# Expert matrices laid out in pairs and loaded by 4 MB transfers, dense weights laid out by partition

### Which function is being tuned?

```python
def expert_block(args):
    xb, e = args
    return (jax.nn.silu(xb @ w_gate[e]) * (xb @ w_up[e])) @ w_down[e]
...
for i in range(DEPTH):          # 2 layers
    mix = attention(h, ...)     # dense weights: in, out, shared k/v, q
    h = layer_norm(ALPHA * h + mix, ln_g[i, 0], ln_b[i, 0])
    ffn = hier_moe(h, ..., w_gate[i], w_up[i], w_down[i])   # [32, 1024, 512] x2, [32, 512, 1024]
    h = layer_norm(ALPHA * h + ffn, ln_g[i, 1], ln_b[i, 1])
    ple = (p[i] @ w_ple[i]) * jax.nn.sigmoid(h @ w_ple_gate[i])
    h = layer_norm(ALPHA * h + ple, ln_g[i, 2], ln_b[i, 2])
```

### Which lines change?

On the host, gate, up and down matrices are interleaved two by two, so that one partition's rows of two experts lie side by side (32 KB), and a load of two neighbouring slots is one transfer of 4 MB. Loads stay single for the quarters of the first and last group, for the positions 8 to 15 of each layer, and where a pair would pass the end of the ring. A pair is issued once both of its slots are free. The quarters come from copies of their own, `w_gate_first` and `w_down_last`, and the dense weights from arrays in which each partition's values (16 KB; 10 KB for the index weights) are contiguous. Before, a quarter's rows were 4 KB long, the dense ones 2 KB, the index ones 1.3 KB. Semaphore counts go by the number of loads that a slot has had. No computation is changed.

```diff
@@ -56,6 +56,7 @@
 SLOT = 4096
 MORE_SLOTS = 8
 PAIR = 2 * GCH
+TOGETHER = 2
 assert PAIR % MORE_SLOTS == 0 and NGRP % 2 == 0
 
 Q0, K0, V0 = 0, D, D + KV
@@ -64,10 +65,11 @@
 IW0 = IK0 + IDX_DIM
 A_COLS = IW0 + IDX_HEADS
 IDXW = A_COLS - IQ0
-
-
+DENSE = 14
+
+
     with ExitStack() as ctx:
         def sb(name, shape, dt=F32):
             return ctx.enter_context(nc.sbuf_tensor(name, shape, dt))
@@ -220,14 +222,8 @@
 
 
 
-        def cols(w, c0, n):
-            return w[:, c0:c0 + n].rearrange("(k p) n -> p k n", p=P), KC, n
-
-        dense = [cols(w_in_a[0], IQ0, IDXW), cols(w_in_a[0], K0, 2 * KV), cols(w_in_a[0], Q0, 512),
-                 cols(w_in_a[0], Q0 + 512, 512), cols(w_o_a[0], 0, 512), cols(w_o_a[0], 512, 512),
-                 cols(w_pg[0], 0, 512), cols(w_pg[0], 512, 512), cols(w_kv, 0, 2 * KV), cols(w_q_b[0], 0, 512),
-                 cols(w_q_b[0], 512, 512), cols(w_o_b[0], 0, 512), cols(w_o_b[0], 512, 512),
-                 cols(w_pg[1], 0, 512), cols(w_pg[1], 512, 512)]
+        dense = [(w_index[:, :].rearrange("p (k n) -> p k n", k=KC), KC, IDXW)]
+        dense += [(w_dense[j, :, :].rearrange("p (k n) -> p k n", k=KC), KC, SLOT // KC) for j in range(DENSE)]
         A_IDX = 0
         W_KV, W_Q, W_O, W_PG = (1, 8), (2, 9), (4, 11), (6, 13)
         K_BANK = (6, 4)
@@ -241,6 +237,35 @@
         assert len(dense) - BEFORE[1] <= SLOTS
         ple_w = hT[:, :, :].rearrange("p k t -> p (k t)").rearrange("p (c n) -> p c n", c=PC)
 
+        def expert_loads():
+
+            loads, c = [], 0
+            while c < NGRP * GCH:
+                quarters = c < GATE_CHUNKS or c >= NGRP * GCH - DOWN_CHUNKS
+                one = quarters or abs(c - SLOTS) < GATE_CHUNKS or c % TOGETHER
+                n = 1 if one else TOGETHER
+                loads.append((c, n))
+                c += n
+            return loads
+
+        LOAD_OF, arrivals = {}, [0] * SLOTS
+
+        def load_units(layer):
+
+            for c, n in expert_loads():
+                slot = (main[layer].turn + c) % SLOTS
+                yield from [(c, n)] if slot + n <= SLOTS else [(c + i, 1) for i in range(n)]
+
+        position = 0
+        while position < len(STREAM):
+            kind, i = STREAM[position]
+            for c, n in [(0, 1)] if kind == "dense" else load_units(kind):
+                slot = position % SLOTS
+                arrivals[slot] += 1
+                for at_ in range(position, position + n):
+                    LOAD_OF[at_] = (slot, arrivals[slot])
+                position += n
+
         def dense_slot(j):
             return ring[:, DENSE_AT[j] % SLOTS, 0:dense[j][1] * dense[j][2]].rearrange("p (k n) -> p k n", n=dense[j][2])
 
@@ -248,7 +273,8 @@
             landed_here(eng, DENSE_AT[j])
 
         def landed_here(eng, position):
-            eng.wait_ge(landed[position % SLOTS], 16 * (position // SLOTS + 1))
+            slot, loads = LOAD_OF[position]
+            eng.wait_ge(landed[slot], 16 * loads)
 
         def ln_col(n, k, c):
             return cols_ln[:, n, k, c:c + 1]
@@ -349,19 +375,22 @@
             def load_dense(j):
                 sp.dma_start(dense_slot(j), dense[j][0]).then_inc(landed[DENSE_AT[j] % SLOTS], 16)
 
-            def load_expert(S, layer, first_group, c, place=MIDDLE):
+            def load_expert(S, layer, first_group, c, place=MIDDLE, n=1):
 
                 kind, j = divmod(c % GCH, LANES)
                 w, rows_each = (w_gate, w_up, w_down)[kind], ROWS_OF[kind]
-                e0 = (first_group + c // GCH) * LANES
-                slot = ring[:, (S.turn + c) % S.slots, :]
+                pair0 = (first_group + c // GCH) * (LANES // TOGETHER)
+                s = (S.turn + c) % S.slots
                 if in_quarters(kind, place):
-                    each = rows_each // LANES
-                    src = w[layer, e0:e0 + LANES, :, :].rearrange("e (p r) f -> p e r f", r=rows_each)
-                    src, slot = src[:, :, j * each:(j + 1) * each, :], slot.rearrange("p (e r f) -> p e r f", e=LANES, r=each)
+                    src = (w_gate_first, None, w_down_last)[kind][layer, j, :, :]
+                    slot = ring[:, s, :]
+                elif n == TOGETHER:
+                    src = w[layer, pair0 + j // TOGETHER, :, :, :].rearrange("p e f -> p (e f)")
+                    slot = ring[:, s:s + n, :].rearrange("p n f -> p (n f)")
                 else:
-                    src = w[layer, bass.ds(e0 + j, 1), :, :].rearrange("e (p r) f -> p (e r f)", r=rows_each)
-                sp.dma_start(slot, src).then_inc(S.landed[(S.turn + c) % S.slots], 16)
+                    src = w[layer, bass.ds(pair0 + j // TOGETHER, 1), :, j % TOGETHER, :].rearrange("q p f -> p (q f)")
+                    slot = ring[:, s, :]
+                sp.dma_start(slot, src).then_inc(S.landed[s], 16)
 
             def slot_free(position):
 
@@ -385,10 +414,12 @@
             for layer in range(DEPTH):
                 S, M = main[layer], more[layer]
                 start = BEFORE[layer] + layer * NGRP * GCH
-                for c in range(NGRP * GCH):
-                    if c == SLOTS:
+                units = list(load_units(layer))
+                behind_first = next(c for c, _ in units if c >= SLOTS)
+                for c, n in units:
+                    if c == behind_first:
                         sp.wait_ge(router_dot, TB * layer + TB)
-                        sp.dma_start(ple_w, w_ple[layer].rearrange("(k p) n -> p k n", p=P)).then_inc(small_in, 16)
+                        sp.dma_start(ple_w, w_ple[layer].rearrange("p (k n) -> p k n", k=PC)).then_inc(small_in, 16)
                     if c == (NGRP - 1) * GCH:
                         sp.wait_ge(max_ready, layer + 1)
                         top = sp.value_load(most[0:1, 0:1], min_val=0, max_val=T)
@@ -401,8 +432,9 @@
                                         sp.wait_ge(M.used, r * (NGRP * GCH) + i * PAIR + (m + 1))
                                         load_expert(M, layer, i * 2, m)
                             sp.wait_ge(M.used, MORE_SLOTS + (ROUNDS - 1) * NGRP * GCH)
-                    slot_free(start + c)
-                    load_expert(S, layer, 0, c, FIRST if c < GCH else LAST if c >= (NGRP - 1) * GCH else MIDDLE)
+                    for i in range(n):
+                        slot_free(start + c + i)
+                    load_expert(S, layer, 0, c, FIRST if c < GCH else LAST if c >= (NGRP - 1) * GCH else MIDDLE, n)
 
                 for j in range(BEFORE[layer], BEFORE[layer + 1]):
 
@@ -1387,7 +1419,7 @@
                             turn(event + 2, 2, 1)
 
 
 
 
 def kernel(**inputs):
@@ -1405,6 +1437,22 @@
     of_event = np.concatenate([by_rows[:, :, :1], by_chunks[:, :, 1:]], axis=2).reshape(P, 3 * DEPTH, 2, KC)
     inputs["ln_cols"] = np.concatenate([of_event, by_chunks[:, :, 0]], axis=1)
     inputs["b_router"] = np.concatenate([inputs["b_router_group"], inputs["b_router_expert"]], axis=1)[None]
+    def by_partition(w, c0, n):
+        return w[:, c0:c0 + n].reshape(KC, P, n).transpose(1, 0, 2).reshape(P, KC * n)
+
+    a, o_a, q_b, o_b, pg = (inputs[name] for name in ("w_in_a", "w_o_a", "w_q_b", "w_o_b", "w_ple_gate"))
+    inputs["w_index"] = by_partition(a[0], IQ0, IDXW)
+    blocks = [(a[0], K0), (a[0], Q0), (a[0], Q0 + 512), (o_a[0], 0), (o_a[0], 512), (pg[0], 0), (pg[0], 512),
+              (inputs["w_kv_shared"], 0), (q_b[0], 0), (q_b[0], 512), (o_b[0], 0), (o_b[0], 512), (pg[1], 0), (pg[1], 512)]
+    inputs["w_dense"] = np.stack([by_partition(w, c0, SLOT // KC) for w, c0 in blocks])
+    inputs["w_ple"] = inputs["w_ple"].reshape(DEPTH, PC, P, D).transpose(0, 2, 1, 3).reshape(DEPTH, P, PC * D)
+    gate = inputs["w_gate"].reshape(DEPTH, NE, P, LANES, SLOT // LANES)[:, :LANES]
+    inputs["w_gate_first"] = gate.transpose(0, 3, 2, 1, 4).reshape(DEPTH, LANES, P, SLOT)
+    down = inputs["w_down"].reshape(DEPTH, NE, P, LANES, SLOT // LANES)[:, NE - LANES:]
+    inputs["w_down_last"] = down.transpose(0, 3, 2, 1, 4).reshape(DEPTH, LANES, P, SLOT)
+    for name in ("w_gate", "w_up", "w_down"):
+        w = inputs[name].reshape(DEPTH, NE // TOGETHER, TOGETHER, P, SLOT)
+        inputs[name] = w.transpose(0, 1, 3, 2, 4)
     arrays, args = {}, []
     for name in INPUTS:
         a = np.ascontiguousarray(inputs[name])
```

More of the change, by code:

```diff
@@ L66, with trunk @@
 IDXW = A_COLS - IQ0
-def trunk(nc, x, p, w_in_a, w_o_a, w_kv, w_q_b, w_o_b, w_router, b_router,
-          w_gate, w_up, w_down, w_ple, w_pg, ln_g, ln_b, ln_cols, out):
+DENSE = 14
+def trunk(nc, x, p, w_index, w_dense, w_router, b_router,
+          w_gate, w_up, w_down, w_gate_first, w_down_last, w_ple, ln_g, ln_b, ln_cols, out):
     with ExitStack() as ctx:
@@ L1387, in _ @@
                             turn(event + 2, 2, 1)
-INPUTS = ["x", "p", "w_in_a", "w_o_a", "w_kv_shared", "w_q_b", "w_o_b", "w_router", "b_router", "w_gate", "w_up", "w_down", "w_ple", "w_ple_gate", "ln_g", "ln_b", "ln_cols"]
```

(1 more changed line is left out.)

### What did one profiled run look like?

The page is one execution under the profiler, slowest core; times in us unless marked ns, Lnnn a source line. Parts: engine busy times, 40 slices in busy tenths (PEclk is TensorE's granted clock), DMA queues, the critical chain, the costliest instruction groups (busy, mean ns, idle before and its releaser), DMA issues.

```text
span 1157.6 us, 11865 instructions
## 1 busy us (share of the span) xinstructions
PE 909.7 (79%) x5070; PEld 402.1 (35%) x5070; DVE 271.8 (23%) x706; ACT 181.5 (16%) x418; POOL 22.8 (2%) x34
## 2 busy tenths in 40 slices
PE   8999976676767676688999998686766676766996
PEld 6865331222122222132488553131312122211333
DVE  4744311001010101010734361010101010101056
ACT  2233210101010101010324241010101001100121
POOL 0001000000000000000200100000000000000011
PEclk9999998889798989789999999888888878887998
DMA  9984899999999999999994189999999999999951
GB/s 353 406 352 162 357 428 427 429 428 427 427 427 428 427 427 428 427 421 401 386 416 188 61 311 427 429 427 427 429 427 427 430 427 427 429 427 424 415 225 37
DMA packets 52076, 439.32 MB, mean 380 GB/s; under 512 B 3890, under 2 KB 5554, under 8 KB 29490
## 3 DMA queue, kind: packets, MB, share of 16 engines
q1 hardware_dynamic: 50514, 436.86, 90.8%
q10 hardware_dynamic: 1120, 1.57, 0.4%
q0 software_dynamic: 384, 0.05, 0.0%
HBM read 437.42 MB, written 1.05 MB: 379 GB/s over the span
## 4 chain that ended last, share of the span: by engine, by line
DMA 51%; PE 44%; DVE 3%; SPq 1%; issue 1%; ACT 0%; DVEq 0%
DMA ring<-in_w_down 18%; DMA ring<-in_w_gate 16%; DMA ring<-in_w_up 15%; PE bank L1282 13%; PE bank L1062 7%; PE bank L1070 6%; PE bank L1320 6%; PE bank L1181 5%; PE bank L1268 3%; PE bank L1155 1%; SPq L364 1%; PE bank L1172 1%; DMA ring<-in_w_in_a 1%; DVE acc L936 1%; PE bank L1218 1%
## 5 line engine op out<-in xcount | busy, mean ns | idle before, releaser
L1282 PE MATMUL bank<-ring,scratch 128*32 128x512 f32 x2048 | 305.3, 666 | 106.9 <-DMA ring<-in_w_up 67.1
L1320 PE MATMUL bank<-ring,scratch 128*32 128x512 f32 x1024 | 172.7, 715 | 80.5 <-DMA ring<-in_w_down 69.7
L1282 PEld LDWEIGHTS bank<-ring,scratch 128*32 128x32 f32 x2048 | 70.5, 119 | 299.2 <-issue 153.5
L1320 PEld LDWEIGHTS bank<-ring,scratch 128*32 128x32 f32 x1024 | 37.9, 127 | 203.2 <-DMA ring<-in_w_down 101.7
L936 DVE TENSOR_TENSOR acc<-acc,bank 128x512 f32<-128x512 f32 x60 | 39.5, 677 | 283.5 <-PE bank L1352 283.5
L1268 PE MATMUL bank<-scratch,h 128*128 128x128 f32 x512 | 71.6, 289 | 26.4 <-DVE acc L936 19.1
L1268 PEld LDWEIGHTS bank<-scratch,h 128*128 128x128 f32 x512 | 62.9, 197 | 61.1 <-issue 57.6
L1062 PE MATMUL bank<-hT,ring 128*128 128x256 f32 (+2 forms) x464 | 83.2, 336 | 0.9 <-DMA ring<-in_w_in_a 0.9
L553 ACT ACTIVATE scratch<-bank,cols_ln 128x128 f32<-128x128 f32 x128 | 51.7, 454 | 200.7 <-PE bank L1268 199.3
L1062 PEld LDWEIGHTS bank<-hT,ring 128*128 128x128 f32 (+1 forms) x464 | 72.6, 189 | 9.6 <-ACT hT L463 1.5
L1070 PE MATMUL bank<-ring,hT 128*128 128x512 f32 (+1 forms) x208 | 70.5, 495 | 0.4 <-ACT hT L472 0.4
(11 more groups left out here) (155 smaller groups left out, 538.8 us busy)
## 6 DMA issues: line engine op xcount, KB each, us to landing
ring<-in_w_gate SPq DMA_DIRECT2D x64, 2048.0 KB, 31.8
ring<-in_w_up SPq DMA_DIRECT2D x64, 2048.0 KB, 35.3
ring<-in_w_down SPq DMA_DIRECT2D x64, 2048.0 KB, 35.9
ring<-in_w_ple_gate SPq DMA_DIRECT2D x4, 2048.0 KB, 24.0
ring<-in_w_in_a SPq DMA_DIRECT2D x3, 2048.0 KB, 17.3
ring<-in_w_o_a SPq DMA_DIRECT2D x2, 2048.0 KB, 21.2
ring<-in_w_q_b SPq DMA_DIRECT2D x2, 2048.0 KB, 20.0
ring<-in_w_o_b SPq DMA_DIRECT2D x2, 2048.0 KB, 20.9
```

The costliest lines, as they stand in the source:

```text
L1282: ins = mm(o[lane, :], xgT[:, k, lane], expert_row(S, first_slot, kind, quarters, e, k), start=(k == 0), stop=(k == GATE_ROWS - 1))
L1320: return mm(bank[4 + half_][lane, :], midT[:, k, lane], expert_row(S, c, DOWN, in_quarters(DOWN, place), e, k)[:, half_ * 512:(half_ + 1) ...
```

### How long did it take before?

| | value |
|---|---|
| median of 3 runs | 1159.26 us (1158.64 to 1159.7) |
| the profiled execution's own time | 1159.76 us |
| span of its profile | 1157.6 us |
| PE (matmul) busy | 909.7 us, 79% |
| DVE, ACT busy | 271.8 us, 181.5 us |
| read from HBM | 437.42 MB, 379 GB/s over the span |
| packets of the DMA engines | 52076, of them 29490 under 8 KB |
| chain that ended last | DMA 51%, PE 44%, DVE 3% |

### What happened to the run time?

The edit hardly moved the run time (-0.16%).

The changed kernel takes 1157.11 us (median of 20 runs, 1154.59 to 1161.21), the kernel before in the same rounds 1159.16 us (20 runs). The ratio is 0.9984, 95% interval 0.9978 to 0.999: 2 us faster, about 0.16%, where 8.3 us were forecast. The span of the profiled execution is 1155.3 us instead of 1157.6.

The account below looks back on a forecast made before the run. The prediction took weight transfers at 427 to 428 GB/s to bound both expert stages. It summed 1159.3 - 3.0 (quarters) - 5.0 (pairs) - 0.3 (index weights) = 1151.0 us, 8 times in 10 between 1146.5 and 1157.

Parts of the forecast that it names:

- What bounds the kernel: Both expert stages, about 118 to 545 us and again to 1110: weight transfers at 427 to 428 GB/s; attention and gates unchanged.
- The quarters' longer rows: Last group's quarters in each layer, rows of 16 KB instead of 4 KB: 1.5 us saved per layer, 3.0 in all.
- the index weights, 0.3: Index weights land sooner, but TensorE's wait for them was only 0.95 us: 0.3 us saved.
- the dense weights' too: Dense loads other than the index weights run ahead of need, so their longer rows save nothing.
- The pairs, 5 us: Expert loads behind the ring's first end: 69 pairs as 4 MB transfers save 5 to 8.5 us, taken as 5.
- the rows' price: DMA cost per row, 9 to 15 ns; 4 rows fewer per engine and load give 37 to 62 ns.
- A pair queues up to one load less: Pairs wait for two free slots: up to 4.9 us less queued, but awaited transfers had 23 to 30 us to go.
- The strongest way to slower: Rows of 32 KB cut into short packets: 138 loads cost 37 us more, kernel about 1193 us; slower at 0.06.
- The sum, 1151.0 us: Whole kernel: 1159.3 less 3.0 for quarters, 5.0 for pairs and 0.3 for index weights.

### Why was the prediction wrong?

The main cause of the small gain: the change made the weight stream about 8 us shorter, and a 256 KB load of the side input p, on another queue, became late by it. p shares the DMA engines with the weights row by row; with weight rows of 32 KB it took 27.1 us in layer 0 instead of 17.1, TensorE stood 9.3 us, and the stage's last products began at 547.9 us, at TensorE's own pace and 8 us past the last landing of weights (539.8). With p in rows of 2 KB, so with half as many turns, the changed kernel took 1150.8 us; with only the last group's weights back in rows of 16 KB it took 1150.6 us; as it is, 1157.1 us.

- **What bounds the kernel** (the weight stream in both expert stages, attention and gates unchanged): right for layer 1, whose end still hangs on the down weights, and right before the change. The forecast took it to stay true in layer 0, and this step failed. The kernel before asked for p at 517.2 us and had it at 514.7, a slack of only 2.5 us, and the forecast looked at no load but the weights'.
- **The quarters' longer rows, 3.0 us, and the index weights, 0.3:** right in size for the sum, not tried one by one. With all loads single but every new layout in place (the dense weights' too, forecast at nothing) the kernel took 1155.4 us against 1159.0, 3.7 us less. The last products of layer 0 began 1.8 us earlier (543.6 against 545.4) and those of layer 1 4.2 us earlier (1105.7 against 1109.9). The rate over the quarters went from 404 to 427 GB/s in that kernel.
- **The pairs, 5 us (5 to 8.5 by the rows' price):** right in size. Pairs are worth 4.6 us (1155.4 without them, 1150.8 with them and p in time). The price per row behind it, 9 to 15 ns, is about 10 ns by the trace: one row of 32 KB has a median of 1.216 us, two of 16 KB take 1.226 us. 69 pairs save 8 rows each on every engine, 69 x 8 x 10 ns = 5.5 us.
- **A pair queues up to one load less, and the queue doesn't run dry:** right. The middle windows show the DMA engines at a share of 1.00 to 1.01, at 429 to 431 GB/s.
- **The strongest way to slower, long rows cut into short packets:** didn't come. The trace of the changed kernel holds 9216 packets of 32 KB, which is 72 pairs of 128 rows, all whole.
- **The sum, 1151.0 us:** with the one missed wait taken away it is what the chip gives, 1150.8 and 1150.6 us. That it comes so close is in part luck: 3.7 us stood against 3.3 forecast, 4.6 against 5.0, and the two errors cancel. The forecast's range, 1146.5 to 1157, and its 0.84 for a gain of over 0.2% missed because they left no room for a load outside the stream. The missing term was 27.1 - 17.1 = 10 us more for p. About 2.5 us of that were slack, and both its issue and TensorE's need of it came earlier, as the stream was faster. TensorE took up p 9.3 us later than with p in time (520.2 against 510.9). At the stage's end 6.5 us of that were left (547.9 against 541.3), as with p in time TensorE stood for the down weights instead.

How it could have been read beforehand: the list of DMA issues of the kernel before has the two loads of p, 256 KB each, at a median of 16.3 us to landing, though its bytes alone would take 0.6 us at 427 GB/s. Such a ratio is a reason to ask what the load waits for. Here it took turns with the weights, and the change doubled the length of their turn. The slack of 2.5 us stood in the timeline. The Trainium skill ("DMA: Bandwidth & Descriptors", section "Issuing engines are not separate DMA queues") says that transfers begun by different engines run on the same 16 DMA engines and interleave. The trace agrees: while p was under way, its queue and that of the weights stood at 3.8% and 96.6% of the same 16 engines.

### What carries over to other kernels?

When the rows of a bulk transfer become longer, count the rows of every small load on another queue that runs beside it: here each of its rows cost one row of the bulk stream, so its 16 rows took 19.8 us where they had taken 10.7. Lay such small loads out by partition, in few rows, or keep the bulk rows short just where the small load is due; either gave back 6 us here. And a gain on a stream is only worth the slack of the next thing that TensorE waits for, so list the loads that are due near the end of the stage with their landing and the time they are asked for.

### What did the runs show of the hardware?

- Two queues shared each DMA engine one row for one row, whatever the rows' lengths: 130 to 131 with rows of 16 and 1 KB, 63 to 62 with 32 and 1 KB, 62 to 63 with 32 and 2 KB, 139 to 139 again with 16 and 1 KB. The same 256 KB landed after 27.1 us in 16 rows for each engine and after 16.9 us in 8, both beside rows of 32 KB.
- A row of 32 KB travels as one packet of 1.216 us, against 0.613 us for 16 KB, 0.162 us for 4 KB and 0.088 us for 2 KB (medians of the traces before and after): a fixed part of about 10 ns, and 27.2 GB/s for each engine beyond it.
- The wait for p cost more than its length. TensorE had stood since 510.95 us; its granted clock was 1.00 from 510 to 515 us, 0.51 from 515 to 520 and 0.50, the lower of its two levels (1.2 instead of 2.4 GHz), from 520 to 525. The transposes of p then took 1.11 us instead of 0.66 and the 16 products of the side input 8.74 instead of 7.10.
- TensorE's busy time fell from 909.7 to 879.1 us with pairs (880.0 with p in time, 911.2 with all loads single), at the same 5070 matmuls and nearly the same mean clock, and at most 4.6 of these 30 us can be in the time. Most lay in stretches that the weight stream bounds: from 926 to 1026 us the busy time fell from 71.8 to 65.4 us at 410 and 408 matmuls, while the stream went from 427 to 430 GB/s. The records of the expert products are hardly shorter (666 and 658 ns for gate and up, 715 and 712 for down, in the mean), so they overlap more. Why wasn't tried.
- In layer 0, 5.4 us before the change and 5.7 after it passed from the issue of p to the start of its first row, and 1.1 and 1.7 us from the end of its last row to the landing. The issuing instruction itself took 2.2 and 2.3 us of the first part. In layer 1 it took 0.4 us, and the first row started 3.6 and 3.7 us after the issue. What the other 3 us are stays open.
